# Adding the last token tile's expert rows on VectorE instead of TensorE in a two-layer MoE encoder

## The diff under test

The plan has the kind `rows` for tile 3 too, in the place of `row_sums`. The diagonal matrices, their matmuls, the two banks, the two additions of the banks and their three semaphores are gone.

```diff
@@ finish_plan
-            + [("rows", 2), ("ln2", 1)] + ple[3] + [("ln2", 2), ("row_sums", 3), ("ln2", 3)])
+            + [("rows", 2), ("ln2", 1)] + ple[3] + [("ln2", 2), ("rows", 3), ("ln2", 3)])
@@ build_finish
-    diag = sb("diag", [P, TOP_K, P])
-    sums = [ctx.enter_context(nc.psum_tensor(f"finish_row_sums{n}", [P, 512], F32)) for n in range(2)]
-    w_ready, diag_ready, rows_summed = (sem(n) for n in ("round_weights_ready", "diagonals_ready", "rows_summed"))
@@ ScalarE
-        eng.wait_ge(w_ready, 1)
-        for k in range(TOP_K):
-            act(eng.mul(diag[:, k, :], ident[:, :], w_now[:, 3, k:k + 1]).then_inc(diag_ready, 1), diag_ready)
@@ VectorE
-        dve(tt(w_now[:, :, :], w_now[:, :, :], keep["pick_w"][:, :, :], ALU.mult).then_inc(w_ready, 1), w_ready)
+        dve(tt(w_now[:, :, :], w_now[:, :, :], keep["pick_w"][:, :, :], ALU.mult).then_inc(dve_done, 1), dve_done)
@@
-            elif kind == "row_sums":
-                i = a[0]
-                eng.wait_ge(rows_summed, 1)
-                dve(tt(x[:, i, 0:512], x[:, i, 0:512], sums[0][:, :], ALU.add).then_inc(dve_done, 1), dve_done)
-                dve(tt(x[:, i, 512:1024], x[:, i, 512:1024], sums[1][:, :], ALU.add).then_inc(dve_done, 1), dve_done)
@@ TensorE
-            elif kind == "row_sums":
-                i = a[0]
-                eng.wait_ge(diag_ready, TOP_K)
-                for k in range(TOP_K):
-                    n = i * TOP_K + k
-                    eng.wait_ge(row_in[n % NB], 16 * (n // NB + 1))
-                    for half in range(2):
-                        ins = mm(sums[half][:, :], diag[:, k, :], rows[:, n % NB, 512 * half:512 * half + 512],
-                                 start=k == 0, stop=k == TOP_K - 1)
-                ins.then_inc(rows_summed, 1)
```

## The computation

```python
    for i in range(DEPTH):
        ...
        x = _layer_norm(DN_ALPHA * x + mix, ln1_g[i], ln1_b[i])
        ffn = _moe(x.reshape(-1, d), router_w[i], router_bias[i], ...)     # 8 of 64 experts for each token, and a shared one
        ple = jax.nn.sigmoid(x @ ple_gate_w[i]) * (p[i] @ ple_w[i])
        x = _layer_norm(DN_ALPHA * x + ffn + ple, ln2_g[i], ln2_b[i])
```

## The kernel as it stood

| | us |
|---|---|
| median of 3 executions | 3421.66 |
| lowest and highest | 3421.49, 3432.38 |
| the profiled execution: its time | 3416.14 |
| the profiled execution: its span | 3414.6 |
| TensorE matmul busy | 3236.8 (95%) |
| VectorE busy | 891.6 (26%) |
| ScalarE busy | 609.6 (18%) |
| GpSimd busy | 523.5 (15%) |

### Its profile

How to read it: one execution, slowest core, us unless ns; L and a number is a source line. 1 busy time by engine, 2 the same in 40 slices (tenths; PEclk the granted TensorE clock), 3 DMA queues, 4 the chain that set the end, 5 groups by cost and what they waited for, 6 DMA issues and landing times. The chain is left out here.

```text
span 3414.6 us, 31747 instructions
## 1 busy us (share of the span) xinstructions
PE 3236.8 (95%) x10920; PEld 1576.8 (46%) x10920; DVE 891.6 (26%) x1638; ACT 609.6 (18%) x1328; POOL 523.5 (15%) x794
## 2 busy tenths in 40 slices
PE   8999998997899999998889999989979999999988
PEld 3555454464344444443345554544644444444433
DVE  2112663124111111111721125641241111111117
ACT  2122331101111111111121223300011111111111
POOL 1000282003110101011210002810031010101012
PEclk9999999999999999999999999999989999999999
DMA  6211423216799999997462114232067999999974
GB/s 142 74 50 62 84 62 68 86 37 216 241 349 344 350 345 351 344 346 248 181 117 74 50 62 84 62 68 91 33 217 267 339 343 348 357 337 351 343 255 164
DMA packets 245140, 677.83 MB, mean 199 GB/s; under 512 B 45920, under 2 KB 126464, under 8 KB 211968
## 3 DMA queue, kind: packets, MB, share of 16 engines
q1 hardware_dynamic: 216352, 583.63, 50.7%
q0 software_dynamic: 28672, 92.73, 10.2%
HBM read 614.46 MB, written 62.13 MB: 198 GB/s over the span
## 5 line engine op out<-in xcount | busy, mean ns | idle before, releaser
L1955 PE MATMUL expert_gu_bank<-expert_w_gu,expert_xgT 128*96 128x512 f32 x2048 | 903.2, 594 | 0.2
L1135 PE MATMUL act_bank<-xT,wring 128*128 128x512 f32 (+1 forms) x1728 | 764.2, 596 | 2.8 <-ACT work L726 1.4
L1955 PEld LDWEIGHTS expert_gu_bank<-expert_w_gu,expert_xgT 128*96 128x96 f32 x2048 | 324.4, 163 | 480.2 <-issue 480.2
L1135 PEld LDWEIGHTS act_bank<-xT,wring 128*128 128x128 f32 (+1 forms) x1728 | 319.9, 188 | 406.2 <-issue 402.2
L1975 PE MATMUL expert_y_bank<-expert_w_dn,expert_hT 128*96 128x512 f32 x1024 | 460.8, 592 | 0.8 <-ACT expert_hT L2003 0.8
L2026 DVE TENSOR_TENSOR expert_h<-expert_silu,expert_gu_bank 96x256 f32<-96x256 f32 x128 | 53.5, 418 | 864.9 <-ACT expert_silu L1995 864.9
L1975 PEld LDWEIGHTS expert_y_bank<-expert_w_dn,expert_hT 128*96 128x96 f32 x1024 | 160.6, 167 | 206.8 <-issue 205.6
L1915 POOL COPY expert_token_col<-expert_tokens 96x1 int32 (+1 forms) x128 | 23.0, 179 | 1172.5 <-PE expert_x_bank L1944 1146.1
L1995 ACT ACTIVATE expert_silu<-expert_gu_bank 96x256 f32<-96x256 f32 x128 | 48.9, 382 | 843.5 <-PE expert_gu_bank L1955 843.5
L2039 DVE COPY expert_y<-expert_y_bank 96x512 f32<-96x512 f32 x128 | 87.9, 687 | 375.0 <-PE expert_y_bank L1975 375.0
L1944 PEld LDWEIGHTS expert_x_bank<-ident,expert_xg 96*128 96x128 f32 x1024 | 134.2, 202 | 99.7 <-issue 64.0
(11 more groups left out here) (335 smaller groups left out, 2954.1 us busy)
## 6 DMA issues: line engine op xcount, KB each, us to landing
expert_w_gu<-in_exp_w_gate_dram SPq DMA_DIRECT2D x128, 1024.0 KB, 10.2
expert_w_gu<-in_exp_w_up_dram SPq DMA_DIRECT2D x128, 1024.0 KB, 15.4
expert_w_dn<-in_exp_w_down_dram SPq DMA_DIRECT2D x128, 1024.0 KB, 9.0
wring<-in_w_in_dram SPq DMA_DIRECT2D x50, 1024.0 KB, 5.4
y_scratch<-expert_y SPq DMA_DIRECT2D x128, 384.0 KB, 8.9
wring<-in_w_branch_dram SPq DMA_DIRECT2D x12, 1024.0 KB, 5.0
wring<-in_w_out_dram SPq DMA_DIRECT2D x8, 1024.0 KB, 5.1
wring<-in_w_in_dram SPq DMA_DIRECT2D x18, 256.0 KB, 10.8
```

Of the source, the lines that this page charges most:

```text
L1135: ins = mm(out, lhs, rhs, start=n == 0, stop=n == len(pairs) - 1)
L1955: ins = pe.matmul(bg[b][:, :].rearrange("p (a n) -> p a n", a=2), xgT[:, b, k, :], w_gu[:, j, :, k, :], start=k == 0, stop=k == 7)
```

## Forecast, written ahead of the run

With TensorE's row sums gone, VectorE alone was to bound the end of each finishing stage. 3421.66 us plus 8.2 us (second layer) and 8.1 us (first layer) gave 3438 us, range 3433 to 3444.

## On the chip

Change in run time: +0.64%.

The changed kernel takes 3444.8 us (median of 7 executions, 3439.0 to 3450.9) against 3421.7 us for the kernel before (7 executions beside them). The ratio is 1.0064, with a 95% interval of 1.0049 to 1.0079: slower by 22 us (17 to 27 us). The medians by themselves differ by 23.1 us. The profiled execution took 3448.8 us with a span of 3447.3 us.

A forecast was written before the change was run, and what follows sets the result against it.

The forecast's parts named there:

- What bounds the end of the stage: End of the finishing stage: TensorE's 13.75 us of row-sum matmuls set it, sticking out 1.64 us, plus two additions.
- What the change puts in its place: Tile 3: eight more row additions on VectorE, 11.01 us as for tile 2; statistics 8.2 and 8.1 us later.
- The diagonals on ScalarE: Start of the finishing stage: the chain lies in the gate-weight load, so removing eight diagonal matrices gives nothing back.
- The sum: Whole kernel: 3421.66 us plus 8.2 and 8.1 us gives 3438 us, range 3433 to 3444.
- The two terms: Finishing stages: tile 3's statistics start 8.2 us later in the second layer and 8.1 us later in the first.

## Looking back

### Why the direction was right, and the size a little low

**What bounds the end of the stage: right.** The prediction said that TensorE's row-sum matmuls ended the finishing stage, but that they stuck out by only 1.64 us past work that VectorE had to do anyway, with 1.4 us of bank additions behind them. The changed kernel with the eight row additions left out as well agrees: the step from the norm of tile 2 to the statistics of tile 3 shrank to 0.22 us from the 3.03 us of the kernel before. Those 2.8 us were all that the removal could free in a stage.

**What the change puts in its place: right.** The prediction priced the eight additions at 11.01 us by those of tile 2 and had each stage 8.2 and 8.1 us longer. In all three traces of the changed kernel the step takes 11.2 us in place of 3.0 us, 8.2 us more in each of the two layers. With four rows on each engine it was 7.00 us, so the cost grows with the rows that VectorE takes. With the matmuls put back beside the additions, their sums unread, it was 11.26 us: in this stage the matmuls were neither a burden nor a gain.

**The main cause of the outcome, stated outright:** While TensorE made the row sums, VectorE was busy for 11.3 of 14.0 us, nearly all of it with other work of the last tiles. The kernel before, second layer, busy times of TensorE (matmuls, then weight loads), VectorE, ScalarE and GpSimd, then granted clock, DMA share and GB/s:

```profile
3389.00:3403.00 14.00, 13.66 (x32) 5.70 (x30) 11.34 (x16) 3.97 (x6) 0.00 (x0) 1.00 0.17 68
```

So the 13.75 us of matmuls on TensorE ran beside VectorE's work. Moving the sums to VectorE turned 3.0 us of exposed time into 11.2 us, twice, 16.4 us in all of the 18 to 22 us measured. Taking the additions away brought the time back to 3423.9 us, the level of the kernel before (3424.9 us beside it).

**The diagonals on ScalarE: right.** The prediction gave nothing for them, since the chain at the start of the stage lay in the load of the gate weights. With the diagonals gone that load is still on the chain, for 21.48 us of the changed kernel.

**The sum: too small by 7 us, and the range missed by 0.8 us.** The step that failed is "3421.66 + 8.2 + 8.1 = 3438 us" with a range of 3433 to 3444; the median came at 3444.8 (by the ratio, 1.0064 times 3421.66 is 3443.6, just inside). The two terms hold to 0.1 us. What failed is to count nothing outside the finishing stages, and a width of about 5 us on either side for which no working was given; three executions of the kernel before were known then, two of them 0.2 us apart and the third 11 us above. Later executions of the kernel before lay between 3416.6 and 3439.9, those of the changed kernel between 3437.0 and 3450.9. Averaged over 18 executions of the changed kernel and 58 of the kernel before, the difference is 3445.0 - 3426.0 = 19.0 us; in three comparisons, each beside executions of the kernel before, the ratios were 1.0064, 1.0060 and 1.0053, that is 22, 21 and 18 us. The 16.4 us lie inside the last two intervals (13 to 28 and 11 to 25 us) and 0.4 us below the first (16.8 to 27 us).

**What made the first pair of traces differ by 32.7 us.** Outside the finishing stages the first trace of the kernel before was a favourable one. Its attention stretch (from the first to the last of a layer's 16 blocks of window-attention scores on VectorE) took about 101 us in both layers, where every other trace, whichever kernel it was of, has exactly one of the two at 105.3 us, the second trace of the unchanged kernel among them. And in the changed kernel's first trace TensorE waited 3.3 and 4.9 us for its first weights of the second layer; in two further traces of it there was one wait, of 1.4 and 1.9 us. In the work right behind it, TensorE's silence of 37 us between its last matmul of the first layer and its first of the second, in place of 15 us, cost nothing by the clock: in the second trace the first transposes, up to the first projection, took 6.89 us against 6.96 us.

**What stays open.** By the ratios the changed kernel lies 2 to 5.5 us above the 16.4 us that the traces account for. The medians of the kernels with the rows left out and with half of them on each engine lay 4.6 and 1.6 us above their sums too, that with the matmuls beside the additions 1.5 us below (each against the kernel before run beside it). The intervals overlap. The traces sort the same way. From the first matmul of each layer to the first of its experts, both layers together and without their attention stretches, the two traces of the kernel before took 1505.7 and 1507.0 us, the kernel with the matmuls beside the additions 1506.9, that with half of the rows on each engine 1509.6, that with the rows left out 1513.0, and the three of the changed kernel 1513.1 to 1517.3 us. So the excess goes with the missing row-sum matmuls in these eight traces. Part of it lies in the first layer, ahead of any changed line (754.6 to 757.9 us in the changed kernel against 752.5 and 753.5 us), where TensorE's silence between the layers can't be the cause; and both kernels without row-sum matmuls are without the buffers of the diagonals and the two banks as well, so a different placement is a rival. Against both stands that the profiled executions of the kernel before (3416.1 and 3420.0 us) were among its short ones, so that part of the gap is scatter. Whether a few us come with the removal of the matmuls, with the placement, or all of it is scatter, these runs don't tell; no run kept the buffers and dropped the matmuls.

### What to carry to other kernels

Before work is moved from a busy engine to one with a low mean share, look at the stretch where it lands: VectorE's mean share was 26%, but while the matmuls of tile 3 ran it was busy for 11.3 of 14 us. Work on an engine that runs beside the limiting one costs only what sticks out past it (here 1.64 us of 13.75 us, and 1.4 us for adding the result), and moved onto the limiting one it costs its full length there (here 11.0 us). And let the range of a forecast come from the spread of more than three executions; here a single pair of traces differed by twice the effect, so compare stage by stage.

### What the runs showed of the hardware

- A stretch in which VectorE and GpSimd both work on SBUF had two lengths, 101 and 105.3 us, with the same instructions. In the long kind VectorE is busy for longer with the same number of operations (82.4 against 77.3 us for 171 of them in the first layer of two traces of the same kernel), so single operations last longer. VectorE's operation on two elements for each partition in the changed kernel:

```profile
L1069 DVE TENSOR_TENSOR small<-small x14: 160/161/1237, 398.0 to 489.4; 128x2 f32<-128x2 f32 x14
```

  The three numbers are minimum, median and maximum in ns: the median is 161 ns, the longest took 1237 ns, about the length of a GpSimd operation there (1.05 to 1.7 us). The short kind has long ones too (up to 900 ns on this line, up to 1392 ns on L1062), but fewer: of the 62 two-element operations of a stretch (L1060, L1062, L1063 and L1069) 16 to 18 took over 400 ns in each of the nine short stretches, and 20 in each of the seven long ones. By the Trainium skill, page "SBUF — State Buffer", section "SBUF: two separate sides", VectorE operations with two SBUF inputs and GpSimd operations that read SBUF take turns at a shared pair of ports, and the one that comes second waits for the other's whole instruction. The trace is in agreement; that the order of these turns picks the length of the stretch is a guess that wasn't tested.
- By the same section TensorE has ports of its own and never waits for VectorE's. The trace agrees as far as it goes: the 32 row-sum matmuls took 13.90 us from the first start to the last end in the kernel before and also where VectorE began to add from the same row buffers during the last 1.4 us of them, and those eight additions took 11.01 us, against 11.00 to 11.01 us without matmuls beside them.
- For one row VectorE isn't slower than TensorE here. Eight fused multiply-adds of 1024 columns take 1.39 us each with the step to the next (11.1 us from 3425.82 to 3436.92), eight rows by diagonals 13.75 us on TensorE, 1.72 us each. TensorE was the better place only because its matmuls ran beside work that VectorE had to do anyway.
